# Two of sixteen residual row loads moved earlier into their own tiles, and a wait split by bank

## What was changed

Row tiles 10 and 11 get buffers of their own, XK0 and XK1, on memory that gate weights (WG) have left by then, and semaphores of their own. GpSimd's queue issues both loads in the fourth chunk's gates, after its fifth addition (n == 28), where the projections that read the old contents are done. Row tiles 12 and 13 load into XJ0 and XJ1 when row tiles 8 and 9 have been added. Before the first down projection TensorE waits for the copy out of bank 4 (v_ht 13) ahead of the first half and for that out of bank 5 (v_ht 14) ahead of the second, where it waited for all four copies (v_ht 16). The wait ahead of the fourth feed-forward block (qt == 3) is there again; its value was reached long before.

```diff
--- before.py
+++ after.py
@@ -185,6 +185,8 @@
     LN1 = at("LN1", A0 + 24064, [128, 2, D], F32)
     HT1 = [at("HT1%d" % i, A0 + 12288 + 1024 * i, [128, D], F32) for i in range(4)]
     XJ = [at("XJ%d" % i, A0 + 26112 + 1024 * i, [128, D], F32) for i in range(2)]
+
+    XK = [at("XK%d" % i, A0 + o, [128, D], F32) for i, o in enumerate((37376, 9216))]
     HB = [at("HB%d" % i, A0 + o, [128, D], BF16) for i, o in enumerate((28160, 28672, 8192, 8704))]
     DDG = at("DDG", A0 + 44544, [128, 4, 2, 16], F32)
     STC = at("STC", A0 + 44544, [128, 4, 17], F32)
@@ -222,6 +224,7 @@
     d_wgf, d_gs = sems("d_wgf", NWG), sems("d_gs", NWG)
     d_cf, d_cd, d_cb = sem("d_cf"), sem("d_cd"), sem("d_cb")
     d_ln1, d_ln2, d_wdn, d_wf = sem("d_ln1"), sem("d_ln2"), sem("d_wdn"), sems("d_wf", NWS)
+    d_xk = sems("d_xk", 2)
     d_xj, d_hs, d_out, d_hj = sems("d_xj", 2), sems("d_hs", 4), sems("d_out", 2), sems("d_hj", 2)
 
     p_xt, a_xev = sem("p_xt"), sem("a_xev")
@@ -612,18 +615,24 @@
 
     MEAN, VAR, ROOT, RSTD, SHIFT = (STC[:, :, 12 + i] for i in range(5))
 
+    def x_rows(j):
+        if j in (10, 11):
+            return XK[j - 10], d_xk[j - 10], 16
+        return XJ[j % 2], d_xj[j % 2], 16 * (j // 2 + (1 if j < 10 else 0))
+
     def ln_stats(e, c):
         for i in range(4):
             j = 4 * c + i
+            xr, d_xr, landed = x_rows(j)
             for nh in range(2):
                 hsl = slice(nh * 512, (nh + 1) * 512)
                 e.wait_ge(p_wo, 2 * j + nh + 1)
                 if nh == 0:
-                    e.wait_ge(d_xj[j % 2], 16 * (j // 2 + 1))
+                    e.wait_ge(d_xr, landed)
                     if c:
                         e.wait_ge(a_hb, j - 3)
                         e.wait_ge(d_hs[i], 16 * c)
-                e.scalar_tensor_tensor(out=HT1[i][:, hsl], in0=XJ[j % 2][:, hsl], scalar=ALPHA, in1=PS[6 + nh],
+                e.scalar_tensor_tensor(out=HT1[i][:, hsl], in0=xr[:, hsl], scalar=ALPHA, in1=PS[6 + nh],
                                        op0=ALU.mult, op1=ALU.add).then_inc(v_res, 1)
             e.wait_ge(v_res, 2 * j + 2)
             if c and i == 0:
@@ -1088,7 +1097,7 @@
     def pe_ffn(e):
         e.wait_ge(v_ms, 32)
         for qt in range(4):
-            if qt != 2 and qt != 3:
+            if qt != 2:
                 e.wait_ge(v_ht, 4 * qt + 4)
             for f in range(22):
                 n = qt * 22 + f
@@ -1108,12 +1117,13 @@
                     h_transpose(e, 2)
             if qt == 0:
                 h_transpose(e, 3)
-                e.wait_ge(v_ht, 16)
             for jj in range(4):
                 j = qt * 4 + jj
                 for nh in range(2):
                     if j:
                         e.wait_ge(v_res, 32 + 2 * (j - 1) + nh + 1)
+                    else:
+                        e.wait_ge(v_ht, 13 + nh)
                     for f in range(22):
                         if jj == 0 and nh == 0 and f in (0, 20, 21):
                             e.wait_ge(v_at, 22 * qt + max(f + 1, 20))
@@ -1417,9 +1427,14 @@
                             compare_op=ALU.is_ge, fill=0.0).then_inc(g_sel, 1)
 
     def load_x_rows(e, j):
-        if j >= 2:
+        if j in (10, 11):
+            e.wait_ge(p_gate, 2 * (16 + j) + 2)
+        elif j in (12, 13):
+            e.wait_ge(v_res, 2 * (j - 3))
+        elif j >= 2:
             e.wait_ge(v_res, 2 * (j - 1))
-        e.dma_start(out=XJ[j % 2][:], in_=x_tiles[j]).then_inc(d_xj[j % 2], 16)
+        xr, d_xr, _ = x_rows(j)
+        e.dma_start(out=xr[:], in_=x_tiles[j]).then_inc(d_xr, 16)
 
     def ln_shift(e, c, i):
         j = 4 * c + i
@@ -1460,8 +1475,11 @@
                 if n == 2:
                     load_x_rows(e, 0)
                     load_x_rows(e, 1)
+                if n == 28:
+                    load_x_rows(e, 10)
+                    load_x_rows(e, 11)
             if tc:
-                for j in range(4 * tc - 2, 4 * tc + 2):
+                for j in range(12 if tc == 3 else 4 * tc - 2, 4 * tc + 2):
                     load_x_rows(e, j)
         for i in range(4):
             ln_shift(e, 2, i)
```

## The program it belongs to

```python
# y_attn, y_ssm: the two token mixers, each projected to 1024 channels
gates = sigmoid(gate_logits + b_gate)
mixed = gates[..., 0, :] * y_attn + gates[..., 1, :] * y_ssm
mix_out = mixed @ w_out
h = layer_norm(DN_ALPHA * x + mix_out, ln1_g, ln1_b)
ff = (silu(h @ w_ff_gate) * (h @ w_ff_up)) @ w_ff_down      # d_ff = 2816
x = layer_norm(DN_ALPHA * h + ff, ln2_g, ln2_b)
```

## The kernel as it stood

| | before |
|---|---|
| median of 3 runs | 1295.12 us (1294.28 to 1297.09) |
| the profiled execution's own time | 1297.86 us |
| its span on the slowest core (core 6) | 1296.0 us (all cores 1287.8 to 1296.0) |
| mean granted TensorE clock, core 6 | 0.953 |
| TensorE matmul busy | 1162.4 us (90%) |
| VectorE busy | 694.2 us (54%) |
| GpSimd busy | 317.6 us (25%) |
| chain that ended last | PE 80%, DVE 7%, issue 5%, DMA 4%, ACT 3%, POOL 1% |

### Profiler output for the unedited kernel

How to read it: one execution, slowest core, us unless ns; L and a number is a source line. 1 busy time by engine, 2 the same in 40 slices (tenths; PEclk the granted TensorE clock), 3 DMA queues, 4 the chain that set the end, 5 groups by cost and what they waited for, 6 DMA issues and landing times.

```text
span 1296.0 us, 20589 instructions; the slowest of 8 cores (1287.8 to 1296.0 us)
## 1 busy us (share of the span) xinstructions
PE 1162.4 (90%) x7396; PEld 604.6 (47%) x7496; DVE 694.2 (54%) x980; ACT 388.3 (30%) x516; POOL 317.6 (25%) x337
## 2 busy tenths in 40 slices
PE   4789989898689964689999997999999999999997
PEld 4564464646355543434444443444444444444443
DVE  6788749486785759842254543554431251244225
ACT  5461242433443224442215251423011101101110
POOL 4203646343453433112114343303000000000000
PEclk9899899999998975689999998999999999999999
DMA  9837979995954992499235426847164127315102
GB/s 163 186 114 142 126 116 137 127 138 75 138 66 79 110 235 82 163 223 292 86 114 179 147 82 227 292 144 279 66 201 167 71 84 256 131 65 195 65 16 83
DMA packets 49442, 183.48 MB, mean 142 GB/s; under 512 B 5728, under 2 KB 20832, under 8 KB 39904
## 3 DMA queue, kind: packets, MB, share of 16 engines
q1 hardware_dynamic: 36800, 123.93, 29.3%
q0 software_dynamic: 12544, 58.23, 28.3%
HBM read 192.68 MB, written 57.66 MB: 193 GB/s over the span
## 4 chain that ended last, share of the span: by engine, by line
PE 80%; DVE 7%; issue 5%; DMA 4%; ACT 3%; POOL 1%; DVEq 0%; ACTq 0%; POOLq 0%; SPq 0%
PE ps L1102 23%; PE ps L1122 12%; PE ps L809 11%; PE ps L1027 8%; PE ps L855 6%; PE ps L1069 4%; PE ps L823 3%; DMA xin<-x 2%; PE ps L910 2%; PE ps L841 2%; PE ps L1037 2%; PE ps L1042 2%; DVE BM L412 2%; PE ps L1012 1%; DMA XJ<-x 1%
## 5 line engine op out<-in xcount | busy, mean ns | idle before, releaser
L1102 PE MATMUL ps<-xT,WF 128*128 128x512 bf16 x1379 | 302.9, 379 | 1.5
L1102 PEld LDWEIGHTS ps<-xT,WF 128*128 128x128 bf16 x1408 | 137.6, 98 | 165.7
L809 PE MATMUL ps<-xT,WB 128*128 128x512 bf16 x738 | 179.8, 388 | 12.1 <-DVE RC L343 5.8
L735 DVE TENSOR_TENSOR AT<-ps,SG 128x512 bf16<-128x512 f32 x88 | 60.8, 691 | 209.1 <-PE ps L1102 204.2
L1122 PE MATMUL ps<-Wdn,AT 128*128 128x512 bf16 x689 | 151.7, 379 | 2.8 <-DVE xT L653 2.0
L1416 POOL TENSOR_SCALAR_AFFINE_SELECT PB<-PB 128x512 bf16<-128x512 bf16 x150 | 102.9, 705 | 136.0 <-ACT PB L1159 136.0
L1159 ACT ACTIVATE PB<-ps 128x1024 bf16<-128x1024 f32 (+1 forms) x96 | 80.0, 833 | 157.7 <-PE ps L823 157.0
L1316 ACT ACTIVATE SG<-ps 128x512 f32<-128x512 f32 x88 | 52.5, 597 | 225.6 <-PE ps L1102 222.0
L1027 PE MATMUL ps<-xT,WG 128*128 128x512 bf16 x505 | 114.9, 379 | 0.4
L809 PEld LDWEIGHTS ps<-xT,WB 128*128 128x128 bf16 x768 | 71.5, 99 | 92.5 <-issue 22.6
L1122 PEld LDWEIGHTS ps<-Wdn,AT 128*128 128x128 bf16 x704 | 68.7, 98 | 84.9 <-issue 2.0
(11 more groups left out here) (156 smaller groups left out, 1327.7 us busy)
## 6 DMA issues: line engine op xcount, KB each, us to landing
WF<-ffb SPq DMA_DIRECT2D x44, 1024.0 KB, 9.5
WG<-gtb SPq DMA_DIRECT2D x24, 512.0 KB, 3.6
ffb<-w_ff POOLq DMA_DIRECT2D x11, 1024.0 KB, 42.1
XJ<-x POOLq DMA_DIRECT2D x16, 512.0 KB, 3.8
hscr<-HT POOLq DMA_DIRECT2D x16, 512.0 KB, 6.7
XJ<-hscr SPq DMA_DIRECT2D x16, 512.0 KB, 4.4
WB<-w_qkv POOLq DMA_DIRECT2D x5, 1536.0 KB, 14.3
out<-PRE SPq DMA_DIRECT2D x15, 512.0 KB, 2.7
```

The source lines that it names most:

```text
L735: e.tensor_tensor(out=AT[:, f, :], in0=PS[1 + 2 * (f % 2)], in1=SG[:], op=ALU.mult).then_inc(v_at, 1)
L809: ins = e.matmul(PS[bank], lhsT=WB[it % 2][:, kt, off:off + 128], rhs=xT[:, kt, tc * 512:(tc + 1) * 512], start=(kt == 0), stop=(kt == NKT ...
L1102: ins = e.matmul(PS[2 * (f % 2) + which], lhsT=WF[kk % NWS][:, kt, which, (f % 2) * 128:(f % 2) * 128 + 128], rhs=xT[:, kt, qt * 512:(qt + ...
```

## Timing with the edit

The kernel now needs 0.87% less time.

| | before | after |
|---|---|---|
| median of 4 runs each | 1296.09 us (1294.28 to 1297.09) | 1284.86 us (1283.32 to 1285.84) |
| ratio after/before | | 0.9913, 95% interval 0.9900 to 0.9926 |
| profiled execution's own time | 1297.86 us | 1284.46 us |
| its span on the slowest core | 1296.0 us (core 6) | 1282.5 us (core 4) |
| from the first matmul of w_out 2 to the first down projection, eight cores | 120.0 to 122.2 us | 110.2 to 110.4 us |

The account below looks back on a forecast made before the run. TensorE was taken to set the time where the change acts. Savings of 8.05, 1.6 and 2.05 us, together 11.7, minus 1.2 given back, made 10.5 us less: 1284.6 us, range 1281.5 to 1289.0.

Parts of the forecast that it names:

- The main cause: Third chunk's output projection: TensorE's 8.05 us idle waiting for row tile 10 goes when loads are issued in the gates.
- The stall's second price: The 16 matmuls behind the row tile 10 stall take 3.65 us instead of 5.27, so 1.6 us more goes.
- The wait by bank: First down projection: its 2.05 us wait for the copies goes, as bank 4's copy is done before the transposes end.
- The sum: Gains of 8.05, 1.6 and 2.05 us make 11.7; 1.2 us given back leaves 10.5 us less, 1284.6 us.
- The term that was mis-sized: GpSimd's queue: early loads delay row 7's store by 1.1 us, so row 11 comes late; 1.2 us given back.
- The rival: Lower clock in feed-forward, about 1% over 450 us, and a several-us stall at the store: 1297 us or more; slower 0.02.

## Afterwards

### Why the prediction was right

**The main cause.** TensorE stood still for 8.05 us in the third chunk's output projection (5.7 to 8.05 us on the eight cores), because row tile 10 of x was loaded through a buffer that came free only when that projection was under way, and that load shared the DMA engines with four feed-forward weight loads of 1 MB each. It also had a 0.5 MB store, itself delayed to 11.9 us, ahead of it on GpSimd's queue. Loaded during the gates, the tile is there in time. With this part alone the kernel took 0.9935 of the time of before (0.9899 to 0.9970), and its timeline had no stall left there. With the loads left late and the four weight loads held back instead, the load landed in 3.5 us rather than 12.7, the stall was gone too, and the ratio was 0.9937 (0.9911 to 0.9962). So a late issue and the weights in flight were both needed, and taking away either one is enough. Whether moving the store alone would have been enough was not tried.

**The stall's second price.** The forecast was that the 16 matmuls behind the stall, which took 5.27 us at a granted clock of 0.59, would run in 3.65 us. They did, and a little better: after the change all 64 matmuls of this projection took 14.18 us, so 16 take 3.55, and this term was 1.7 us where 1.6 was forecast. That the stall was what lowered the clock is shown by two kernels that lost it in different ways, by early loads and by held weights: in both the 64 matmuls took the same 14.18 us, while a kernel that only split the wait by bank kept the stall and on its slowest core had 16 matmuls in 6.00 us. The Trainium skill, in "TensorE: Matmul & The Clock Gate", section "Part 1: The HAM clock gate", has the array at 1.2 GHz after idleness and 2.4 GHz when busy, with 512-column matmuls starting 426.7 and 215.7 ns apart. The trace agrees: weight loads stand 0.43 us apart behind the stall, which is the lower level, and 14.18 / 64 = 0.22 us is the pace elsewhere. Two of them on core 6 before, neighbours:

```profile
806.31 0.15 PEld L1069 LDWEIGHTS ps<-Wo,MX 128*128 128x128 bf16 x1 [0.28 <-issue]
...
806.73 0.15 PEld L1069 LDWEIGHTS ps<-Wo,MX 128*128 128x128 bf16 x1 [0.28 <-issue]
```

**The wait by bank.** TensorE used to wait for all four copies ahead of the first down projection; the change has it wait for bank 4 ahead of the first half and for bank 5 ahead of the second. The forecast was 2.05 us, since the copy out of bank 4 is done before the last transposes end. The wait is gone from the profile, with 0.18 us of issue time in its place. The part alone, with the loads left late, made the stage behind the stall 1.8 us shorter and left what follows unchanged at 387.2 us; its whole time, at 0.9984 (0.9961 to 1.0007), is too small an effect to be told from none.

**The sum.** 8.05 + 1.6 + 2.05 = 11.7 us was forecast for core 6 ahead of what would be given back. The stage from the first matmul of that output projection to the first down projection went from 122.1 to 110.4 us on core 6, 11.7 us less; by part it was 8.05 for the stall, 1.7 for the matmuls behind it and 1.8 for the wait by bank, together 11.6. The median time of the slowest core went down by 11.2 us, from 1296.09 to 1284.86, where 10.5 us less and 1284.6 were forecast. That the time was met within 0.3 us is luck in part: the forecast started from 1295.12, 1.0 us below the median measured beside the change, and took off 0.7 us less than was won, and the two nearly cancel.

**The term that was mis-sized.** 1.2 us of the gain were given up because the two early loads stand ahead of the store of row tile 7 on GpSimd's queue, and row tile 11 reuses its tile: the store was to land about 13.3 us behind the projection's first matmul, with row 11 due at 12.6. The store was in fact issued 1.0 us later in relation to the output projection (1.03 us behind its first matmul, where it had been 0.03), but it landed at about the same point: 11.9 us behind that first matmul before, 11.7 us after. The first packets of GpSimd's queue went out 6.8 us behind that matmul before and 6.3 us after (at 793.5 on core 6 and 791.0 on core 4), though the issue had moved by 1.0 us; what holds them until then stays open. The issue in the timeline after (core 4):

```profile
785.73 0.57 POOL L1444 DMA_DIRECT2D hscr<-HT  x1 [0.56 <-DVE TM L689]
```

And what the transfer took (KB, us to landing):

```profile
hscr<-HT POOLq DMA_DIRECT2D x1, 512.0 KB, 10.7
```

785.73 + 10.7 = 796.4, and row tile 11 is first added at 798.02, 13.3 us behind the first matmul, when VectorE has just finished with row tile 10. The store was there 1.6 us before it was needed, so the term was 0. That the median fell by 11.2 us and not by 11.7 can't be told from chance: its interval is 9.6 to 13.0 us (0.9926 and 0.9900 of 1296.09).

**The rival.** The way to the other side was that the time won is paid back by a lower clock in the feed-forward, and that a stall of several us moves to the store. It did not happen: the granted clock is 1.00 from the first down projection to the end, before and after, and this stretch took 387.2 and 387.6 us. No stall moved to the store either, as the 64 matmuls in one piece show.

### What to carry to other kernels

When a row names a load as what ended a wait, look at what else is in flight in that window, and at what stands ahead of it on its own queue, before asking for more buffers: here 3.5 us and 12.7 us were the same load, and holding four bulk loads until they did no harm won about as much as two new tiles (0.9937 and 0.9935 of the time). Price a stall of TensorE with the matmuls that follow it: read their duration and the granted clock behind it, not only the idle time. An extra issue on a queue costs only what its successors lack in slack, so look for when the delayed transfer's consumer is due and what sets its landing before booking a loss.

### What the runs showed of the hardware

- A small load beside bulk loads landed about when the bulk did. Alone, 0.5 MB of x landed in 3.5 us; beside 4 MB of weights row tile 10 took 12.7 us on core 6 and row tile 11 took 12.0 us on core 4, nearly as long as the median weight load of 1 MB (14.1 us). Two windows of the DMA view show how (kernel before, core 6, from 791 to 793 and from 789 to 796; packets, MB and share of the 16 engines; q1 carries the weights, q0 what GpSimd issues):

```profile
q1 hardware_dynamic: 72, 0.55, 95.4%
q14 instruction: 1, 0.01, 1.0%
```

```profile
q1 hardware_dynamic: 235, 1.79, 82.9%
q0 software_dynamic: 73, 0.30, 10.4%
```

  Nothing of q0 went out between 786.5 and 793.5, though the store of row 7 had been issued at 786.75; with the weights held its packets went out within 1.5 us of the issue. From 795 to 797 the two queues ran alike, 71 packets of q0 (0.29 MB) and 72 of q1 (0.54 MB). One transfer of 0.5 MB is 144 packets, and 136 of q0 had gone by 797.5: by this count they were the store's, which landed at 786.75 + 11.9 = 798.7, and the load of row 10, issued at 791.71, came behind it. So nearly half of its 12.7 us it stood behind its own queue's store, and for the rest it shared the engines with the weights.

  The Trainium skill, in "DMA: Bandwidth & Descriptors", section "Issuing engines are not separate DMA queues", says that transfers started from different engines run on the same 16 DMA engines and interleave. The trace agrees as to the sharing: what GpSimd had issued was slowed by what SyncE had issued.

- A stall's second price is not in proportion to the stall. Behind the waits for row tile 10, of 4.17 to 8.05 us, 16 matmuls took 5.0 to 6.4 us: 5.30 us behind 4.17 us, 4.97 us behind 6.54 us. Behind waits of 0.3 to 1.9 us in the kernel with the weights held they took 3.6 us, and the granted clock stayed at 1.00. The timeline row of the shortest of the long waits (core 4 of the kernel that only split the wait by bank):

```profile
786.53 5.30 PE L1069 MATMUL ps<-Wo,MX 128*128 128x512 bf16 x16 [4.17 <-DVE HT L626]
```

And the window over it, with a granted clock of 0.67:

```profile
786.00:791.00 5.00, 4.47 (x14) 1.80 (x15) 3.16 (x6) 0.00 (x0) 0.53 (x1) 0.67 0.69 203
```
